# Attention scores per head on halves of TensorE's rows, and the vector c spread from four rows

**Trace summary.** One profiled execution on the slowest core, in us unless ns is written; L12 is line 12 of the kernel. 1 busy time (PEld: TensorE's weight loads), 2 busy tenths in 40 slices (PEclk: granted clock), 3 DMA queues, 4 the chain that ended last, 5 costly groups with the idle time before them and its releaser, 6 DMA issues.

```text
span 295.9 us, 5296 instructions; the slowest of 8 cores (292.5 to 295.9 us)
## 1 busy us (share of the span) xinstructions
PE 283.4 (96%) x1902; PEld 249.5 (84%) x1902; DVE 227.3 (77%) x472; ACT 150.6 (51%) x349; POOL 2.7 (1%) x8
## 2 busy tenths in 40 slices
PE   6699999997999999999999998999999999999994
PEld 3478888887888877888889998999999999999992
DVE  0589699998776989998798487887687586668474
ACT  4244425675755697846453344645363535445350
POOL 1000000000000000000000000000000000000001
PEclk9989999999999999999999999999999999999999
DMA  7999999999979972989979999999999999999202
GB/s 131 296 328 323 332 327 335 314 319 319 310 234 305 313 289 45 264 272 307 323 256 290 301 333 314 342 337 333 316 317 337 333 326 339 313 310 341 81 0 71
DMA packets 23931, 83.42 MB, mean 282 GB/s; under 512 B 2785, under 2 KB 3809, under 8 KB 23906
## 3 DMA queue, kind: packets, MB, share of 16 engines
q1 hardware_dynamic: 23762, 83.09, 88.0%
q10 hardware_dynamic: 144, 0.01, 0.0%
HBM read 82.56 MB, written 0.52 MB: 281 GB/s over the span
## 4 chain that ended last, share of the span: by engine, by line
PE 77%; DMA 9%; DVE 6%; ACT 3%; issue 2%; SPq 1%; DVEq 0%; ACTq 0%
PE ps L1230 28%; PE ps L1211 11%; PE ps L1477 10%; PE ps L1239 7%; PE ps L1241 7%; PE ps L1240 7%; DMA ring<-w 5%; DMA x_and_key<-xk 4%; PE ps L1317 2%; DVE ring L788 2%; PE ps L1487 1%; PE ps L1300 1%; DVE later L900 1%; PE ps L1223 1%; ACT attn L643 1%
## 5 line engine op out<-in xcount | busy, mean ns | idle before, releaser
L1230 PEld LDWEIGHTS ps<-h,ring 128*128 128x128 f32 x672 | 78.6, 190 | 1.6
L1230 PE MATMUL ps<-h,ring 128*128 128x132 f32 x672 | 78.9, 276 | 0.0
L788 DVE SCALAR_TENSOR_TENSOR ring<-ring,c_row 128x1024 f32<-128x1024 f32 x47 | 56.3, 1217 | 1.2 <-DMA ring<-w 1.2
L741 ACT ACTIVATE cgate<-ps,params 128x128 f32<-128x128 f32 x22 | 10.1, 457 | 51.5 <-PE ps L1230 47.6
L1148 DVE SCALAR_TENSOR_TENSOR cgate<-ps,params,cgate 128x128 f32<-128x128 f32 x44 | 15.4, 350 | 20.6 <-ACT cgate L741 19.8
L1167 DVE TENSOR_TENSOR wd_lo<-ring,wd_hi 128x1024 fp32r<-128x1024 f32 x22 | 27.0, 1225 | 5.2 <-ACT wd_hi L755 5.2
L755 ACT ACTIVATE wd_hi<-ring 128x1024 fp32r<-128x1024 f32 x22 | 23.0, 1046 | 1.0 <-PE ps L1477 1.0
L1477 PE MATMUL ps<-wd_hi,ff_hi 128*128 128x512 f32 x44 | 19.2, 435 | 0.1
L1477 PE MATMUL ps<-wd_hi,ff_lo 128*128 128x512 f32 x44 | 17.4, 394 | 0.0
L1477 PE MATMUL ps<-wd_lo,ff_hi 128*128 128x512 f32 x44 | 17.3, 393 | 0.0
L1148 DVE SCALAR_TENSOR_TENSOR cval<-ps,params,cval 128x128 f32<-128x128 f32 x44 | 15.3, 349 | 2.2 <-ACT cval L741 1.0
(11 more groups left out here) (188 smaller groups left out, 566.5 us busy)
## 6 DMA issues: line engine op xcount, KB each, us to landing
ring<-w SPq DMA_DIRECT2D x124, 512.0 KB, 18.0
ring<-xr SPq DMA_DIRECT2D x5, 512.0 KB, 16.0
w_value<-w SPq DMA_DIRECT2D x4, 512.0 KB, 18.5
x_raw<-xb SPq DMA_DIRECT2D x4, 512.0 KB, 7.2
w_u<-w SPq DMA_DIRECT2D x4, 512.0 KB, 17.4
xj_raw<-xb SPq DMA_DIRECT2D x3, 512.0 KB, 17.8
w_key<-w SPq DMA_DIRECT2D x3, 512.0 KB, 19.1
rows<-xr SPq DMA_DIRECT2D x3, 512.0 KB, 10.0
```

The costliest lines, as they stand in the source:

```text
L741: a_.activation(runs(dst[f % 2][:, :]), own_rows(src), ACT.Identity, scale=c_("conv_w", 2 * 2 * FT + j, 2 * 2 * FT + j + 1), bias=c_("conv ...
L788: v_.scalar_tensor_tensor(out=src, in0=src, scalar=1.0, in1=c_row[:, :], op0=ALU.mult, op1=ALU.mult, accum_out=mod_sum[:, n:n + 1]).then_i ...
L1230: mm = t_.matmul(dst, raw(chunk, k), moving(k), start=(k == 0), stop=(k == KT - 1))
```

**Starting point.**

| | before |
|---|---|
| median of 3 runs | 296.8 us (295.89 to 298.34) |
| profiled execution | 297.72 us |
| span of the slowest core in it | 295.9 us (8 cores: 292.5 to 295.9) |
| granted TensorE clock, mean per core | 0.991 to 1.000 |
| TensorE busy | 283.4 us (96%) |
| VectorE busy | 227.3 us (77%) |
| ScalarE busy | 150.6 us (51%) |
| DMA | 83.42 MB, mean 282 GB/s |
| chain that ended last, by engine | TensorE 77%, DMA 9%, VectorE 6%, ScalarE 3% |

**Computes.**

```python
D_MODEL, SEQ, D_POOL, D_ATTN, HEAD_DIM, N_HEADS, D_FF = 1024, 1024, 512, 512, 64, 8, 2816
def reference(x, c, ...):                       # batch 1, one layer
    mod = silu(c) @ ada_w + ada_b               # 6 vectors of 1024
    shift1, scale1, gate1, shift2, scale2, gate2 = split(mod, 6)
    h = rmsnorm(x, norm1_g) * (1 + scale1) + shift1
    u, q, k, v = split(h @ w_in, [512, 1024, 1536])
    y_pool = pool_mixer(u, ...)                 # trailing means over 2, 4, 8, 16, then a map per group
    q, k = rmsnorm per head of 64 (q), (k)
    # stick-breaking attention, 8 heads, strictly causal (s < t)
    z = q @ k.T / 8
    log_1m = where(causal, log_sigmoid(-z), 0)
    later = reversed cumsum(log_1m) - log_1m    # over the keys
    a = exp(where(causal, log_sigmoid(z) + later, -inf))
    o = rmsnorm per head (a @ v)
    x = x + gate1 * (concat(y_pool, o) @ w_out)
    h2 = rmsnorm(x, norm2_g) * (1 + scale2) + shift2
    gate, val = split(causal_conv3(h2 @ w_up), 2)
    return x + gate2 * ((silu(gate) * val) @ w_down)
```

**Change tried.** The score products are made per head: eight in a step, each with the 64 rows of one head (the first or the second half of the partitions), 128 columns of keys and 66 columns of queries. The two groups are now the even and the odd heads, which lie on the two halves of the rows; their products alternate and go to two PSUM banks. The mask products of both groups follow behind all score products. The wait for the attention weights of the step before now stands ahead of all score products of a step. Which head lies where in the attention weights follows from that.

The row c comes in as four rows of 256 on partitions 0, 32, 64 and 96. Four products with one row each copy it to all partitions, in four PSUM banks, with one signal at the end, and both halves of silu wait for that. The first piece of ada_w is summed in one operation of 1,024 columns, no longer in two of 512. Then six instead of four products of ones with ones follow, whose result is not used.

```diff
--- before.py
+++ after.py
@@ -171,7 +171,6 @@
         c_row, head_sb = new("c_row", [P, D]), new("head", [P, HEAD_END])
         mod_sum = new("mod_sum", [P, 6 * KT])
         modc = new("modc", [P, 6 * KT])
-        sum_half = new("sum_half", [P, 1])
         gain = new("gain", [P, 2 * KT])
         qk_gain = new("qk_gain", [P, 1])
         x_own = new("x_own", [P, KT, OWN])
@@ -196,7 +195,7 @@
         h_at = take(4 * KT * OWN)
         h_own, mix = at("h_own", [P, KT, OWN], F32, h_at), at("mix", [P, KT, Q], F32, h_at)
         sq = at("sq", [P, KT, OWN], F32, h_at)
-        c_line = at("c_line", [P, D], F32, h_at)
+        c_line = at("c_line", [P, D // QUARTERS], F32, h_at)
         win_a = at("win_a", [P, GROUPS, OWN], F32, h_at)
         win_b = at("win_b", [P, GROUPS, OWN], F32, h_at + 4 * GROUPS * OWN)
         xss, rstd_x = new("xss", [P, NB]), new("rstd_x", [P, NB])
@@ -369,6 +368,10 @@
         def flat(ap):
             return ap.rearrange("p a b -> p (a b)")
 
+        def head_at(h):
+
+            return UH * (h % 2) + h // 2
+
         def uc(g):
             return slice(UC * g, UC * g + UC)
 
@@ -436,7 +439,7 @@
 
         @block.sync
         def _(sp):
-            sp.dma_start(c_line[0:1, :], crow).then_inc(s_cb, 16)
+            sp.dma_start(c_line[0:P:P // QUARTERS, :], crow).then_inc(s_cb, 16)
             for chunk in STREAM:
                 if chunk[0] == "x":
                     b = chunk[1]
@@ -508,8 +511,9 @@
             act.dma_start(head_sb[:, :], cb).then_inc(s_head, 16)
             act.preload_act_table_set("silu_and_others")
             for h in range(2):
-                act.wait_ge(s_cspread, h + 1)
-                a_.activation(c_row[:, 512 * h:512 * h + 512], ps[:, O0 + h, :], ACT.Silu).then_inc(s_crow, 1)
+                act.wait_ge(s_cspread, 1)
+                a_.activation(c_row[:, 512 * h:512 * h + 512].rearrange("p (j n) -> p j n", j=2),
+                              ps[:, O0 - 2 + 2 * h:O0 + 2 * h, 0:256], ACT.Silu).then_inc(s_crow, 1)
             act.preload_act_table_set("natural_log_exp_and_others")
 
             def wk_high(k):
@@ -981,20 +985,8 @@
             chained(v_.tensor_scalar(modc[:, 0:KT], c_("scale1_b"), 1.0, None, ALU.add))
             v_.scalar_tensor_tensor(out=qk_gain[:, :], in0=c_("q_g"), scalar=HD ** -0.5, in1=c_("k_g"),
                                     op0=ALU.mult, op1=ALU.mult).then_inc(s_setup, 1)
-            dve.wait_ge(*arrived(("ada", 0)))
-            for h in range(2):
-
-                dve.wait_ge(s_crow, h + 1)
-                src = raw(("ada", 0))[:, HALF * h:HALF * h + HALF]
-                into = sum_half[:, :] if h == 0 else mod_sum[:, 0:1]
-                ins = v_.scalar_tensor_tensor(out=src, in0=src, scalar=1.0, in1=c_row[:, HALF * h:HALF * h + HALF],
-                                              op0=ALU.mult, op1=ALU.mult, accum_out=into)
-                if h == 0:
-                    chained(ins)
-                    chained(v_.tensor_scalar(modc[:, 0:1], sum_half[:, :], modc[:, 0:1], None, ALU.add))
-                else:
-                    ins.then_inc(s_adasum, 1)
-            gain_of(0)
+            dve.wait_ge(s_crow, 2)
+            scale_of(0)
             joint_low(0)
             wk_low(0)
             scale_of(1)
@@ -1309,16 +1301,21 @@
                 if t in MIXED:
                     pe.wait_ge(s_qmix, MIXED.index(t) + 1)
                 q = q_mix[MIXED.index(t)] if t in MIXED else q_pad[:, :, :, runs_of(t)[0], :]
-                for g in range(NU):
-                    if NU * t + g >= 3:
-
-                        pe.wait_ge(s_attn, NU * t + g - 2)
-                    for p in range(2 * g, 2 * g + 2):
-                        mm = t_.matmul(zps(t, g)[:, Q * (p % 2):Q * (p % 2) + Q], keys_of[:, P * p:P * p + P], q[:, :, p, :],
-                                       start=(p % 2 == 0), stop=True, skip_group_check=True)
-                    if t < MASKED_STEPS:
-                        mm = add(zps(t, g).rearrange("p (h t) -> p h t", t=HQ), ident_b[:, :], bc(mask_b[:, t, :], [P, UH, HQ], 1))
-                    mm.then_inc(s_z, 1)
+                if t:
+
+                    pe.wait_ge(s_attn, NU * t + NU - 3)
+                for p in range(PAIRS):
+
+                    for g in range(NU):
+                        rows = slice(HD * g, HD * g + HD)
+                        mm = t_.matmul(zps(t, g)[:, HQ * p:HQ * p + HQ], keys_of[rows, P * p:P * p + P], q[rows, g, p, :],
+                                       start=(p == 0), stop=True, skip_group_check=True)
+                        if p == PAIRS - 1 and t >= MASKED_STEPS:
+                            mm.then_inc(s_z, 1)
+                if t < MASKED_STEPS:
+                    for g in range(NU):
+                        add(zps(t, g).rearrange("p (h t) -> p h t", t=HQ), ident_b[:, :],
+                            bc(mask_b[:, t, :], [P, UH, HQ], 1)).then_inc(s_z, 1)
 
             def exponents(t):
                 for g in range(NU):
@@ -1341,7 +1338,7 @@
                 for h in range(HEADS):
                     p, rows = h // 2, slice(HD * (h % 2), HD * (h % 2) + HD)
                     mm = add(ps[rows, O0 + p // 2, Q * (p % 2) + HQ * a:Q * (p % 2) + HQ * b], v[:, HD * h:HD * h + HD],
-                             attn[:, h, a:b, :].rearrange("p r t -> p (r t)"), first=(t == 0 and p % 2 == 0))
+                             attn[:, head_at(h), a:b, :].rearrange("p r t -> p (r t)"), first=(t == 0 and p % 2 == 0))
                 mm.then_inc(s_av, 1)
 
             def pool_map():
@@ -1367,10 +1364,11 @@
 
             pe.wait_ge(s_fill, 1)
             pe.wait_ge(s_cb, 16)
-            for h in range(2):
-                t_.matmul(ps[:, O0 + h, :], ones[0:1, :], c_line[0:1, 512 * h:512 * h + 512], start=True,
-                          stop=True).then_inc(s_cspread, 1)
-            ones_squared(4, 2)
+            for j in range(QUARTERS):
+                row = slice(P // QUARTERS * j, P // QUARTERS * j + 1)
+                mm = t_.matmul(ps[:, O0 - 2 + j, 0:256], ones[row, :], c_line[row, :], start=True, stop=True)
+            mm.then_inc(s_cspread, 1)
+            ones_squared(6, 2)
             for pair in range(KT // 2):
                 for unit in (keys, values):
                     for k in (2 * pair, 2 * pair + 1):
@@ -1537,7 +1535,7 @@
         dst[:, cols[name]] = a
     head = np.concatenate([col(ada_b[ADA_ORDER[SCALE1]]), col(i["norm1_g"]), np.tile(np.asarray(i["q_norm_g"])[0], 2)[:, None],
                            np.tile(np.asarray(i["k_norm_g"])[0], 2)[:, None]], 1)
-    crow = np.ascontiguousarray(np.asarray(i["c"]).reshape(1, D))
+    crow = np.ascontiguousarray(np.asarray(i["c"]).reshape(QUARTERS, D // QUARTERS))
     pw = np.ascontiguousarray(np.asarray(i["pool_w"])[0].transpose(1, 0, 2))
     first = np.eye(P, dtype=np.float32)
     return w, first_keys, head, crow, first, par, tab, pw
@@ -1576,7 +1574,7 @@
 
 def build_program(nc):
     n_w = len(W_ROWS)
-    shapes = {"w": (n_w, P, CH), "cb": (P, HEAD_END), "crow": (1, D), "xk": (LONE, P, CH), "xb": (NB - 1, P, CH), "xr": (NB, P, D), "xo": (P, KT, OWN),
+    shapes = {"w": (n_w, P, CH), "cb": (P, HEAD_END), "crow": (QUARTERS, D // QUARTERS), "xk": (LONE, P, CH), "xb": (NB - 1, P, CH), "xr": (NB, P, D), "xo": (P, KT, OWN),
               "first": (P, FIRST_END), "par": (P, PAR_END), "tab": (P, TAB_END), "tab2": (P, TAB2_END), "pw": (P, GROUPS, P)}
     aps = [nc.dram_tensor(name, shape, F32, kind="ExternalInput").ap() for name, shape in shapes.items()]
     out = nc.dram_tensor("rows", (P, D), F32, kind="ExternalOutput").ap()
```

**After the run.** The kernel now needs 0.87% more time.

The changed kernel took 299.08 us (median of 8 runs, 298.29 to 300.73) and the kernel before, beside it, 296.56 us (8 runs): a ratio of 1.0087, 95% interval 1.0068 to 1.0106. That is 2.5 us slower, inside the range and inside the 1% that the prediction thought likeliest.

A forecast was written before the change was run, and what follows sets the result against it. The prediction took TensorE to bound the attention steps. About +1 us for the score products, 0.5 us for the moved wait and nothing from the start led to 298.3 us, range 294.6 to 303.5 us.

The forecast's parts named there:

- the 1%: Whole kernel: the time changes by no more than 1% either way, chance 0.55.
- If loads of the two halves overlap, a step takes about 0.85 to 1.2 us.: Score products in the nine attention steps: with overlapping loads, 0 to 3 us more in all; if they queue, 7 us.
- About 0.9 us of work: Old score products: eight records on 128 rows in each of nine steps, from 139.78 to 140.77 us in one.
- I take partial overlap, about +1 us.: Score products, all nine steps: weight loads of the two row halves overlap only partly, about 1 us more.
- I add 0.5 us: Attention steps: both groups wait for the step before's weights and the first group's scores come later, 0.5 us more.
- The start brings nothing.: Kernel start: c's spread gets shorter, but ScalarE's next work waits for a transfer at 10.50 us, so nothing is gained.
- two more products of ones fit into TensorE's idle time: Kernel start, ahead of the first key product: the two added products fit where TensorE idles.
- The rival: Score products: loads and streams of the row halves overlap as the outputs' do, 294.3 us; no separate chance given.

The follow-up runs named there:

- the second time: Both parts of the change together, unaltered, measured once more beside the kernel before: ratio 1.0082, interval 1.0056 to 1.0107.

**Why the prediction was right in its size and partly wrong in its terms.**

**The main cause.** The score products on halves of the rows cost TensorE time and save none, because each pair of them takes the 0.11 us of its weight loads of 128 columns, however few columns stream. From the first score product of step 0 to that of step 8 the kernel before took 72.0 us, the changed kernel 73.6 us, and a kernel with only the new scores 73.6 us. Of these 1.6 us, 0.5 to 0.6 are the new order with its earlier wait (72.5 us with that alone), and the other 1.1 are the half rows.

**"If loads of the two halves overlap, a step takes about 0.85 to 1.2 us."** This held, with 1.04 us. The prediction took the load of 128 columns, not the stream, as what limits the new products, from the 52 ns that 64 more columns add to a load. In the changed kernel the two halves do run at once: four records are in flight in the 0.39 us where there were two, so a pair takes 0.11 us. With 64 key columns per product a step's sixteen records fell from 1.04 to 0.61 us, 54 ns per pair; with half the query columns they stayed at 1.01 us. So a float32 load of 128 columns takes the 0.11 us that the stream of 132 columns took before, eight pairs take what eight records took, and half the streaming is saved for nothing. The Trainium skill, in "TensorE: Matmul & The Clock Gate", section "LDWEIGHTS (loading the stationary operand)", says that a load's time goes by its columns and not by its rows; an estimate by its formula is 107 ns for 128. The trace agrees: a load record of 128 columns lasts 188 ns with 64 rows and 189 ns with 128, and the pairs follow each other every 0.11 us.

**"About 0.9 us of work" in the old step.** From the first score record to the first of the outputs it is 0.99 us, and the 0.62 us of the outputs were counted in just that way. So the sum began 0.1 us per step too low, and the products themselves got only 0.05 us longer in a step (0.99 to 1.04 us).

**"I take partial overlap, about +1 us."** The sum came out, 1.1 us, but by luck, for another reason. The overlap is whole, and most of the cost is that of changing over: the first score product starts 0.32 us after the product ahead of it and not 0.23, since its load no longer runs behind that product; the sixteen records take 1.04 us and not 0.99; and where mask products on all rows follow, scores and masks take 1.37 us and not 1.21. A step without masks thus loses 0.14 us and one with masks 0.25 us, except in steps 1 and 3, where TensorE waits anyway. The prediction had no term for this. "TensorEngine Tiling (Array Packing)" of the Trainium skill, section "Key Properties", says that a change of the tiling mode drains TensorE. The trace fits that, with 0.09 us more at each way in, also when the products were narrower, and a first load that starts 0.31 us after the product ahead instead of together with it.

**"I add 0.5 us" for the moved wait.** Right: 0.5 to 0.6 us with the order changed alone. TensorE's idle time for the attention weights rose from 0.5 to 1.4 us there, since the wait now comes ahead of the first group's products and masks, which used to fill it. The later signal of the first group cost nothing that shows: from step 4 on the order alone left every step as it was.

**The start brings nothing.** Supported, within the scatter. With the new start alone the mean span over the cores was 292.9 us against 292.8 us. The spread of c fell from 3.75 to 1.24 us, but the first piece of ada_w and then the first x and key rows arrive only after it. That two more products of ones fit into TensorE's idle time was right, but they didn't fill it: ahead of the first key product TensorE idled 1.8 us in the mean of the eight cores with the new start alone, and 0.8 us before. On four cores, where it was one before, the granted clock then fell to half (1.2 GHz), and the next products of 512 columns lasted 0.63 us and not 0.39. The prediction had no term for this either.

**The size.** The sum had 1.5 us, and 2.5 us were measured (2.4 us the second time). The attention steps explain 1.6 us. The mean core in the second measurement was 1.9 us slower; the cores with a granted clock of 0.999 or more were 1.5 us slower (295.3 against 293.8 us), so the 0.3 us between the attention steps and the mean core may be the lower clock at the start, which 20 of 56 core spans of the changed kernel show and 5 of 64 before. No run tested this by itself. The rest, about 0.5 us, is in how far the slowest core lies above the mean; with the scores alone that distance shrank by 0.6 us, so this part can't be told from scatter.

**The rival.** "Loads and streams of the row halves overlap as the outputs' do", 294.3 us: they overlap, but the outputs load 64 columns and the scores 128. At 64 columns the scores do reach the outputs' pace, 0.61 us against 0.62. That pace in all nine steps would have saved 0.37 us in each against the true 0.99 us, 3.3 us and not 2.5.

**What to carry to other kernels.**

Splitting a float32 product of 128 rows and two zero-padded heads into two products of half the rows and half the moving columns halves the streaming, but not the weight loads: count the load of each product beside its stream and take the longer. Here it could pay only with narrower weights (0.61 us a step with 64 columns), or, which no run tried, with a moving side so long that the stream is still the longer one. Each change between half rows and all rows has a price of its own, here about 0.1 us, so products of one kind belong together, and work that used to stand between two waits must not end up behind both. And when a piece of work gets shorter at a place where TensorE then waits, look at the granted clock of what follows.

**What the runs showed of the hardware that was not expected.**

Products on the two row halves start together (7 ns apart) and keep step: a pair took 54 ns less with 64 columns of weights than with 128, and with 128 it took the same 0.11 us for 33 moving columns as for 66. Going from products on all rows to products on half of them cost 0.09 us at every entry, and the first pair about 0.05 us more. Four products with one row each, on partitions 0, 32, 64 and 96 and with 256 moving columns, took 1.24 us where two of 512 columns on partition 0 took 3.75 us: a third of the time for as many columns. Halving the loads freed 0.43 us in each step, but the stretch over eight steps got shorter by 2.4 us and not 3.4. Longer waits for ScalarE's attention weights ahead of steps 2 and 3 took most of the rest, so there TensorE is not the only bound.
